# Recurrence kernel: three inversion levels in 32-column operands and 32x32 products, and new orders of the engines' work

### What is the reference?

```python
def step(S, inp):
    r_t, w_t, k_t, v_t, kk_t, a_t = inp
    s_kk = jnp.einsum('bhvk,bhk->bhv', S, kk_t)
    S = S * w_t[:, :, None, :] - s_kk[..., None] * (kk_t * a_t)[:, :, None, :] + v_t[..., None] * k_t[:, :, None, :]
    y = jnp.einsum('bhvk,bhk->bhv', S, r_t) if emit else None
    return S, y

S, ys = lax.scan(step, state0, xs, reverse=reverse)
```

### What was edited?

Masks and `joint` operands of levels 2, 3 and 4 become 32 columns wide (HALF) where they were 64 (CHUNK); the copy into `joint` writes 32 columns a group without repeating them. The products of those levels are made in four tiles of 32x32 for each of the 8 groups, where they were two of 64x64 by 64x32. The orders of the tensor, scalar, vector and GpSimd engines in the recurrence are set anew; for the first three the new order alone is shown.

```diff
--- before.py
+++ after.py
@@ -42,6 +42,9 @@
 STREAMS = ([(CTX_AT + P, True), (CTX_AT, True), (CTX_AT, False), (CTX_AT + P, False)] +
            [(OWN + i * P, False) for i in range(OTHERS)] + [(0, True), (0, False)])
 STEPS = len(STREAMS)
+
+
+NARROW = (2, 3, 4)
 BACK_END, PASSED, EMIT = 2, 4, STEPS - 2
 
 
@@ -136,7 +139,7 @@
         link(self.nc.gpsimd.memset(part, 1.0))
         self.cut(part, -half, [[-2 * half, blocks], [0, half]], 1)
         self.cut(part, 2 * half - 1, [[2 * half, blocks], [0, half]], -1)
-        self.spread(self.keep.m_level[j], CHUNK)
+        self.spread(self.keep.m_level[j], HALF if j in NARROW else CHUNK)
 
     def kept(self):
         keep, work, link = self.keep, self.work, self.link
@@ -664,7 +667,7 @@
     seen_all = sb("seen", [P, 2, 2, 2 * PAIRS * CHUNK])
     seen = [[seen_all[:, b, e].rearrange("p (c u t) -> p c u t", c=2, t=CHUNK) for e in range(2)] for b in range(2)]
     part = lambda name: sb(name, [P, GROUPS, HALF])
-    joint, carry = [sb(f"joint{j}", [P, GROUPS, CHUNK]) for j in LEVELS], [part(f"carry{j}") for j in LEVELS]
+    joint, carry = [sb(f"joint{j}", [P, GROUPS, HALF if j in NARROW else CHUNK]) for j in LEVELS], [part(f"carry{j}") for j in LEVELS]
     turned, high_inverse, high_turned = map(part, ("turned", "high_inverse", "high_turned"))
     corner, edge = part("corner"), [part(f"edge{b}") for b in range(2)]
     full = [sb(f"full{b}", [P, 2, PAIRS, CHUNK]) for b in range(2)]
@@ -677,7 +680,7 @@
     side_w = [sb("side_w", [P, D])] + [flat(seen_all[:, b]) for b in range(2)]
     reads = [side_w[0][:, b * PAIRS * P:(b + 1) * PAIRS * P].rearrange("p (u t) -> p u t", t=P) for b in range(2)]
     gate_ps, ql_ps = [sum_ps, work_ps], high_ps
-    SPREAD_BEFORE = {0: (3, 0), 4: (0, 2), 1: (4, 0), 2: (1, 1), 3: (2, 1)}
+    SPREAD_BEFORE = {0: (3, 0), 1: (4, 0), 2: (1, 1), 3: (2, 1), 4: (0, 2)}
     level_ps = [low_ps[:], low_ps[:], low_ps[:], high_ps[:, 0], high_ps[:, 0]]
 
 
@@ -849,8 +852,7 @@
                     wait(pe, "ql", 1)
             for p, c in both:
                 i = c * PAIRS + p
-                for e in range(2):
-                    rows = rows_of(e)
+                for rows in [quarter(g) for g in range(4)] if j in NARROW else [rows_of(e) for e in range(2)]:
                     last = nc.tensor.matmul(level_ps[j][rows, i, :], joint[j][rows, i, :], carry[j][rows, i, :], start=True, stop=True)
             last.then_inc(S[f"carried_mm{j}"], 1)
 
@@ -1169,6 +1171,9 @@
             nc.vector.transpose(flat(turned[:]), flat(level_ps[j - 1] if j else carry[0][:])).then_inc(S[f"turned{j}"], 1)
             wait(dve, f"turned{j}", s + 1)
             wait(dve, f"carried_mm{j}", s)
+            if j in NARROW:
+                nc.vector.copy_predicated(joint[j][:], on_groups(keep.m_level[j]), turned[:]).then_inc(S[f"joint{j}"], 1)
+                return
             nc.vector.copy_predicated(joint[j][:].rearrange("p i (b t) -> p i b t", b=2),
                                       on_groups(keep.m_level[j]).rearrange("p i (b t) -> p i b t", b=2),
                                       turned[:, :, None, :].broadcast_to([P, GROUPS, 2, HALF])).then_inc(S[f"joint{j}"], 1)
@@ -1283,112 +1288,114 @@
         def _(pe):
             t = Tensor(pe)
             for v in range(-3, STEPS + 2):
...
                 if v == -1:
...
+                    t.side(4)
                 if on(v - 1):
                     t.from_values(v - 1, 0)
...
                 if on(v):
                     t.carried(v, 1)
                 if on(v - 1):
                     t.corner(v - 1)
...
+                if on(v - 2):
+                    t.ends(v - 2, 1)
+                if v == 0:
+                    t.side(9)
                 if on(v + 1):
                     t.scores(v + 1)
+                if v == 0:
+                    t.side(10)
+                if on(v - 1):
+                    t.full(v - 1)
                 if v == -1:
                     t.side(5)
...
                 if on(v):
                     t.carried(v, 2)
                 if on(v - 1):
...
+                    t.from_state(v - 1, 0)
                 if on(v + 3):
                     t.gates(v + 3)
+                if on(v - 1):
+                    t.solve(v - 1, 0)
+                if v == -1:
+                    t.side(6)
+                if on(v + 1):
+                    t.tokens(v + 1)
+                if on(v):
+                    t.carried(v, 3)
+                if on(v - 1):
+                    t.ends(v - 1, 0)
                 if v == -2:
...
+                    t.side(2)
+                    t.side(3)
+                if v == -3:
+                    t.side(0)
+                if v == -1:
+                    t.side(7)
                 if on(v - 1):
                     t.from_values(v - 1, 1)
+                if on(v + 1):
+                    t.carried(v + 1, 0)
+                if on(v + 1) and emits(v + 1):
+                    t.seen(v + 1)
+                if on(v + 2):
+                    t.values(v + 2)
                 if v == -1:
...
+                    t.side(8)
                 if on(v - 1):
...
+                    t.from_state(v - 1, 1)
+                if on(v):
+                    t.carried(v, 4)
+                if on(v - 1):
+                    t.solve(v - 1, 1)
+                if v == -3:
+                    t.side(1)
 
         @block_of_engines.scalar
         def _(act):
             t = Scalar(act)
...
+            for v in range(-8, STEPS):
+                if on(v + 1):
+                    t.carry(v + 1, 3)
+                if on(v + 8):
+                    t.rows(v + 8)
+                if on(v):
+                    t.solved(v, 0)
+                if on(v + 4):
+                    t.decays(v + 4)
+                    t.rates(v + 4)
+                    t.logs(v + 4)
+                if on(v + 2):
+                    t.tokens(v + 2)
+                if on(v):
+                    t.sums(v, 1)
+                if on(v) and emits(v):
+                    t.y(v, 0)
+                if on(v + 2):
+                    t.carry(v + 2, 1)
+                if on(v + 1):
+                    t.inverse(v + 1)
+                    t.left(v + 1)
+                if on(v):
+                    t.solved(v, 1)
+                if on(v + 4):
+                    t.falls(v + 4)
+                if on(v + 1):
+                    t.corner(v + 1)
+                if on(v + 2):
+                    t.carry(v + 2, 2)
+                if on(v + 3):
+                    t.values(v + 3)
                 if on(v + 4):
                     t.rises(v + 4)
...
                 if on(v + 1):
+                    t.full(v + 1)
                     t.sums(v + 1, 0)
...
                 if on(v + 3):
                     t.edges(v + 3)
...
+                if on(v) and emits(v):
+                    t.y(v, 1)
                 if v == -2:
                     t.side()
...
 
         @block_of_engines.vector
         def _(dve):
@@ -1400,68 +1407,68 @@
             for buf in grown:
                 t.link(nc.vector.memset(buf[:], 1.0))
             wait(dve, "unit", 1)
...
+            for v in range(-3, STEPS + 1):
+                if on(v + 1):
+                    t.joint(v + 1, 1)
                 if on(v + 1) and emits(v + 1):
                     t.seen(v + 1)
+                if on(v + 2):
+                    t.asked(v + 2)
+                if on(v):
+                    t.turned(v)
+                if on(v + 3):
+                    t.cumulate(v + 3)
                 if on(v + 1):
                     t.joint(v + 1, 2)
+                if on(v - 1):
+                    t.grow(v - 1, 1)
+                if on(v + 3):
+                    t.rates(v + 3)
+                if on(v - 1):
+                    t.decay(v - 1, 1)
                 if on(v + 3):
                     t.removed(v + 3)
+                if on(v):
+                    t.begin(v)
                 if on(v + 2):
                     t.fold(v + 2)
                     t.near(v + 2)
...
                 if on(v + 1):
                     t.joint(v + 1, 3)
                 if on(v + 2):
                     t.joint(v + 2, 0)
+                if on(v + 3):
+                    t.gains(v + 3)
+                if on(v + 2) and emits(v + 2):
+                    t.reads(v + 2)
+                if on(v + 1):
+                    t.joint(v + 1, 4)
                 if on(v):
                     t.grow(v, 0)
...
                     t.decay(v, 0)
+                if on(v + 1):
+                    t.kept(v + 1)
                 if on(v + 3):
                     t.added(v + 3)
...
 
         @block_of_engines.gpsimd
         def _(pool):
             t = Pool(pool, Link(pool_link, pool))
             for buf in joint:
-                t.link(nc.gpsimd.tensor_copy(buf[:], on_groups(keep.unit_wide)))
+                t.link(nc.gpsimd.tensor_copy(buf[:], on_groups(keep.unit if buf.shape[-1] == HALF else keep.unit_wide)))
```

(81 more changed lines are left out.)

### Where does the old version spend its time?

One profiled execution on the slowest core, in us unless ns is written; L12 is line 12 of the kernel. 1 busy time (PEld: TensorE's weight loads), 2 busy tenths in 40 slices (PEclk: granted clock), 3 DMA queues, 4 the chain that ended last, 5 costly groups with the idle time before them and its releaser, 6 DMA issues. The chain is left out here.

```text
span 764.8 us, 20059 instructions; the slowest of 8 cores (744.0 to 764.8 us)
## 1 busy us (share of the span) xinstructions
PE 700.0 (92%) x8680; PEld 553.3 (72%) x8680; DVE 384.6 (50%) x642; ACT 274.9 (36%) x582; POOL 109.5 (14%) x187
## 2 busy tenths in 40 slices
PE   3699999999999799999997999979799999899995
PEld 3467687777888599999997899854343577699742
DVE  3766332777411688999997854325400233333131
ACT  5633102222200567777774622332121354300001
POOL 1000223323110523222212100030050000000000
PEclk9779999999999599999997955779789999989998
DMA  8960410110021830010004000043990900069330
GB/s 266 339 234 2 124 37 27 43 42 27 28 80 31 249 113 18 19 31 18 18 18 141 4 3 2 3 180 111 220 339 1 375 11 0 1 197 373 124 160 27
DMA packets 18587, 77.14 MB, mean 101 GB/s; under 512 B 2082, under 2 KB 2466, under 8 KB 16196
## 3 DMA queue, kind: packets, MB, share of 16 engines
q1 hardware_dynamic: 16580, 71.51, 28.6%
q10 hardware_dynamic: 1920, 4.36, 1.8%
HBM read 73.86 MB, written 2.00 MB: 99 GB/s over the span
## 5 line engine op out<-in xcount | busy, mean ns | idle before, releaser
L298 PE MATMUL front_banks<-h_hi,in_hi 128*128 128x512 f32 (+1 forms) x288 | 74.7, 368 | 1.8 <-ACT h_hi L572 1.2
L298 PE MATMUL front_banks<-h_hi,in_lo 128*128 128x512 f32 (+1 forms) x288 | 73.0, 362 | 0.0
L298 PE MATMUL front_banks<-h_lo,in_hi 128*128 128x512 f32 (+1 forms) x288 | 71.3, 360 | 0.0
L298 PEld LDWEIGHTS front_banks<-h_hi,in_hi 128*128 128x128 f32 x288 | 48.9, 192 | 13.4 <-ACT h_hi L572 3.3
L298 PEld LDWEIGHTS front_banks<-h_hi,in_lo 128*128 128x128 f32 x288 | 48.8, 192 | 8.6
L298 PEld LDWEIGHTS front_banks<-h_lo,in_hi 128*128 128x128 f32 x288 | 47.9, 189 | 8.6 <-issue 0.4
L1172 DVE COPY_PREDICATED joint<-m_level,turned 128x512 f32<-128x512 uint8 x65 | 48.7, 749 | 2.2
L453 DVE COPY rk<-front_banks 128x1280 f32<-128x1280 f32 x10 | 14.9, 1492 | 67.9 <-PE front_banks L298 67.9
L854 PE MATMUL low_ps<-carry,joint 64*64 64x32 f32 x1248 | 48.8, 232 | 0.2 <-ACT carry L1036 0.2
L515 POOL TENSOR_TENSOR in_lo<-in_raw,in_hi 128x1024 fp32r<-128x1024 f32 x10 | 23.9, 2389 | 169.0 <-ACT in_hi L561 169.0
L854 PEld LDWEIGHTS low_ps<-carry,joint 64*64 64x64 f32 x1248 | 45.0, 150 | 2.1 <-issue 0.3
(11 more groups left out here) (298 smaller groups left out, 1314.8 us busy)
## 6 DMA issues: line engine op xcount, KB each, us to landing
rk<-w_in_dram SPq DMA_DIRECT2D x22, 512.0 KB, 5.7
in_raw<-w_in_dram SPq DMA_DIRECT2D x14, 512.0 KB, 3.7
rk<-w_merge_dram SPq DMA_DIRECT2D x3, 2048.0 KB, 10.0
gate_raw<-w_merge_dram SPq DMA_DIRECT2D x3, 2048.0 KB, 12.8
br_w<-w_merge_dram SPq DMA_DIRECT2D x6, 1024.0 KB, 13.2
x_in<-x_dram SPq DMA_DIRECT2D x10, 512.0 KB, 10.8
kk<-wm_dram SPq DMA_DIRECT2D x4, 1024.0 KB, 12.6
po_w<-w_out_dram SPq DMA_DIRECT2D x1, 4096.0 KB, 14.0
```

Source lines behind the costliest of these rows:

```text
L298: last = nc.tensor.matmul(in_ps[unit_of(j) % 2][:, a:e], w[:, j % 2, k * P:(k + 1) * P], h[:, k, a:e], start=start, stop=stop)
```

### How long did it take before?

| | us |
|---|---|
| median of 3 runs | 764.86 |
| lowest, highest run | 759.59, 770.82 |
| profiled execution: its own time | 766.53 |
| profiled execution: span of its slowest core (core 5) | 764.8 |
| spans of the 8 cores | 744.0 to 764.8 |
| mean granted tensor clock, core 5 | 0.911 |
| busy on core 5: PE, PEld, DVE, ACT, POOL | 700.0, 553.3, 384.6, 274.9, 109.5 |

### Faster or slower?

Change in run time: +3.3%.

| | before | after |
|---|---|---|
| median, us | 765.41 (5 runs) | 789.93 (5 runs) |
| lowest, highest, us | 759.59, 773.78 | 788.39, 800.39 |
| ratio of after to before | | 1.0329, 95% interval 1.0267 to 1.0392 |
| profiled execution: its own time, us | 766.53 | 788.39 |
| profiled execution: span of the slowest core, us | 764.8 (core 5) | 786.6 (core 6) |

The changed kernel is slower by 3.3%, some 25 us. The predicted time was 758.5 us.

A forecast was written before the change was run, and what follows sets the result against it. It took the tensor engine's own work, about 14.9 us a step, as the floor. Shortened waits of 3 and 6 us, less 3 us of added tensor work, gave 6 us off: 758.5 us, between 743 and 772.

The forecast's parts named there:

- Three copies a step: Vector engine, recurrence: three of five predicated copies shrink from 512 to 256 columns, 0.94 us a step, 12.2 us over thirteen.
- the small waits: Recurrence: waits above the tensor engine's own work, 0.2 to 0.4 us a step at full clock, somewhat more after 400 us.
- the tensor engine's floor of 14.9 us a step: Recurrence, 290 to 400 us: the tensor engine's own work, busy 14.9 of each step's 15.3 us, taken as the limit.
- 3 us at the full clock and 6 in the slower tail with the new fill and drain: Recurrence: shortened waits, 3 us at full clock, 6 us in the slower tail and the pipeline's new fill and drain.
- The tensor engine pays 0 to 0.2 us a level: Levels with 32 products of 32x32 for 16 of 64x64: 0 to 0.6 us a step, 0 to 7 us in all.
- The strongest way to a slower time: Small products cost 1.24 us a level, orders hide nothing, low clock lasts longer: 775 us; slower by over 2% 0.08.
- the 6 us: Recurrence: 6 us of shortened waits in the slower tail after 400 us and the pipeline's new fill and drain.

### Why was the prediction wrong?

The main cause of the slowdown: cutting the products of three levels into tiles of 32x32 doubled their number, and the tensor engine, which now ran through them faster than its instructions arrived, stood still at the boundaries of blocks of 256 instructions, until a packet of 256 had come. These block waits grew from 4.4 to 37.2 us in the recurrence of a core, and the recurrence from 220.6 to 247.1 us; the kernel went from 765.41 to 789.93 us, a ratio of 1.033. With the small products and short copies but the old orders the ratio to the kernel before was still 1.026, with 37.0 us of such waits; with the new orders alone it was 1.002; with half of the small products left out of the changed kernel, which brings its instructions back to the old number, 1.003, with 15.7 us of such waits. With the copies alone made short, products left as they were, the ratio was 0.979; adding the small products to that lengthened the recurrence by 31.3 us, and the waits at block boundaries by 31.7. And each of the 279 block waits of the changed kernel between 268 and 500 us ended 1.17 to 1.60 us after an instruction packet had landed.

How the limit shows: in the changed kernel two such waits at neighbouring boundaries end 3.95 us apart (median of 195 pairs on eight cores, 3.6 to 4.5 for eight in ten), 15.4 ns an instruction. The old step had about 945 instructions (6,796 records of the tensor engine in 110 us of steps of 15.3 us), 14.6 us at that pace: it fitted, barely. The new one has 192 more, 1,137, 17.5 us. From the first step's last level product to the thirteenth step's it takes 191.8 us before and 211.5 after, averaged over the cores, 16.0 and 17.6 us a step, the slower steps at the half clock included. The Trainium skill, "Runtime: NRT & Kernel Launch", section "Instruction fetch mechanics", describes blocks of 16 KiB, 256 instructions, which agrees with the packets and with the spacing of the waits here. It also takes the fetch to be hidden behind the engine's own issue of instructions; this case's trace does not agree, with 33 to 41 us of waits a core, and the measurement decides.

Point by point:

- Three copies a step shrink by 0.31 us each, 12.2 us in all. Right in size as work of the vector engine: the copy fell from 754 to 452 ns.
- The vector engine's saving can only close the small waits above the tensor engine's floor of 14.9 us a step: 3 us at the full clock and 6 in the slower tail with the new fill and drain. About right in size: with the copies alone made short the medians were 15 us apart (ratio 0.979, 0.971 to 0.988), but its three shortest runs average only 6 us less than the two shortest of the kernel before, and the recurrence was 10.5 us shorter than in the kernel before's trace; the steps at the full clock give 0.5 us each. The steps took 14.6 us there, so the floor of 14.9 us from the busy time (107.5 of 110 us) was a little too high.
- The tensor engine pays 0 to 0.2 us a level for the small products, 3 us in the sum. This is the step that failed. It priced array work (the time that products hold the engine), in the wrong direction even: a level's products went from 1.05 to 0.68 us. What they cost was never array work but instructions, 64 a level, and the prediction had no term for these. The profile before had the numbers: 69 instruction packets of 256 over the run, and 6,796 records of PE and PEld in a stretch of 110 us, 16.2 ns for each, and one wait of 1.8 to 4.6 us a core near 415 us, at a block boundary.
- The strongest way to a slower time was the full price of the small products, 7 us, and a longer stretch at the low clock: 775 us. The side was right and its first term was not. The time at the half clock did grow, from 21.4 to 46.8 us of a core's recurrence, but behind the block waits: 65 of 68 falls of the clock lie in one of over 0.8 us or in the 3 us after it. It also fell 15 us short.
- The new orders bring a part of the 6 us. Alone they brought nothing that could be measured: ratio 1.002, 0.997 to 1.008.
- The granted clock of the changed kernel was lower (0.907 on average, 0.932 before), but small products with the old orders lost 2.6% at a clock of 0.946, where the kernel before on the same chip had 0.951, so it isn't the main cause. It may be what the whole change lost beyond that; the intervals of 1.026 and 1.033 overlap, and this stays open.
- A block comes no sooner than after some 3.6 to 4.5 us because three things follow each other: the packet itself takes 1.05 us (median), the engine goes on 1.4 us after it has landed, and the next packet starts 1.4 us after that. Why the next packet doesn't start earlier isn't shown. Extra products of one column, in number of instructions the same as the change, brought 13.1 us of block waits where they stood beside small products, and 0.7 us where they alternated with large ones and slowed the engine by themselves. That speaks for the rate at which instructions are used up as what the waits hang on.
- Two of its sums are off by less than 1 us and decide nothing: 0.6 us a step are 7.8 us in thirteen steps, not 7, and 764.86 less 6 us is 758.9 us, not 758.5.

### What carries over to other kernels?

Price a change to small products by instructions as well as by array work: in plain f32 each product is four, and here an engine that used them faster than one in 15 to 16 ns was held up at most boundaries of 256. Such a limit shows as idle time that ends on "issue" in the middle of a group of equal instructions, at multiples of one distance when the instructions are counted; the landing times of the instruction queue's packets then tell whether it is that. And split a change that shortens one engine's work by lengthening another's stream: here the short copies alone gained about 1 to 2%, and the small products lost 3 to 5% against them.

### What did the runs show of the hardware that was not expected?

- 32 products of 32x32 in four tiles took 0.68 us, 16 in two tiles 0.62 us, 16 of 64x64 by 64x32 took 1.05 us: four tiles run side by side almost for the price of two.
- The tensor engine stood still at boundaries of 256 instructions with no semaphore to wait for, 36 times in a recurrence, for 0.96 us in the median and up to 4.9 us, and went on 1.2 to 1.6 us after the landing of an instruction packet.
- 65 of the 68 falls of the granted clock in the changed kernel's recurrence came in such a wait of over 0.8 us or in the 3 us after it.
- Two products of 32x1 ahead of each two of 64x64 added about 0.23 us at the full clock; with 312 of these the kernel took 912.64 us for 754.99. What the change of tile size has of it isn't shown apart.
- A product of one column by one column cost 16 ns a record, more than one of 32x32 in four tiles at 11 ns.
